# A fused two-block network in one launch: the opening stage rebuilt

**Profile.** The page is one execution under the profiler, slowest core; times in us unless marked ns, Lnnn a source line. Parts: engine busy times, 40 slices in busy tenths (PEclk is TensorE's granted clock), DMA queues, the critical chain, the costliest instruction groups (busy, mean ns, idle before and its releaser), DMA issues.

```text
span 2039.7 us, 33055 instructions
## 1 busy us (share of the span) xinstructions
PE 1927.6 (95%) x13867; PEld 1697.2 (83%) x13867; DVE 932.9 (46%) x1677; ACT 750.5 (37%) x1209; POOL 1113.1 (55%) x611
## 2 busy tenths in 40 slices
PE   6879999989999999999999999999999998989997
PEld 4558899987988689878777888888898997989997
DVE  7955441164555693662344111113557756363112
ACT  4333443233233722452323222222335526434443
POOL 6536777764344544344352444444368754777885
PEclk7779999999999999899998999999999999999999
DMA  7376788876213032212421323322255331555653
GB/s 162 117 259 218 262 285 270 278 247 218 80 46 107 14 114 73 63 32 93 144 93 62 104 78 109 103 80 85 90 159 156 110 109 32 179 167 165 183 179 101
DMA packets 299706, 276.72 MB, mean 136 GB/s; under 512 B 19771, under 2 KB 296773, under 8 KB 299301
## 3 DMA queue, kind: packets, MB, share of 16 engines
q1 hardware_dynamic: 297044, 271.43, 42.3%
q10 hardware_dynamic: 2192, 2.77, 0.4%
q0 software_dynamic: 320, 0.40, 0.1%
HBM read 266.70 MB, written 4.19 MB: 133 GB/s over the span
## 4 chain that ended last, share of the span: by engine, by line
PE 83%; DVE 8%; ACT 3%; POOL 2%; issue 2%; DMA 2%; SPq 1%; DVEq 0%; ACTq 0%; POOLq 0%
PE gb L2490 18%; PE gb L2492 17%; PE gb L2491 17%; PE gb L1443 4%; PE gb L1445 4%; PE gb L1444 4%; PE gb L1667 3%; PE gb L1669 3%; PE gb L1668 3%; PE mb L649 2%; POOL wl L2478 2%; PE mb L1175 1%; ACT wh L799 1%; PE mb L1242 1%; DMA raw<-in_w_ada 1%
## 5 line engine op out<-in xcount | busy, mean ns | idle before, releaser
L2478 POOL TENSOR_TENSOR wl<-raw,wh 128x1024 fp32r<-128x1024 f32 (+3 forms) x452 | 980.9, 2188 | 836.5 <-ACT wh L799 836.3
L799 ACT CAST wh<-raw 128x1024 fp32r<-128x1024 f32 (+3 forms) x452 | 418.9, 938 | 738.4 <-PE gb L2492 357.1
L2490 PE MATMUL gb<-xh,wh 128*128 128x256 f32 (+1 forms) x1856 | 604.3, 326 | 16.5 <-DVE xl L1125 6.7
L2491 PE MATMUL gb<-xl,wh 128*128 128x256 f32 (+1 forms) x1856 | 599.9, 323 | 0.0
L2492 PE MATMUL gb<-xh,wl 128*128 128x256 f32 (+1 forms) x1856 | 599.6, 323 | 0.0
L2490 PEld LDWEIGHTS gb<-xh,wh 128*128 128x128 f32 x1856 | 352.3, 190 | 55.5 <-issue 14.9
L2492 PEld LDWEIGHTS gb<-xh,wl 128*128 128x128 f32 x1856 | 352.2, 190 | 27.7
L2491 PEld LDWEIGHTS gb<-xl,wh 128*128 128x128 f32 x1856 | 352.4, 190 | 27.2
L1443 PE MATMUL gb<-wh,xh 128*128 128x256 f32 x608 | 174.7, 287 | 1.4 <-POOL wl L2478 1.3
L1444 PE MATMUL gb<-wh,xl 128*128 128x256 f32 x608 | 172.9, 284 | 0.0
L1445 PE MATMUL gb<-wl,xh 128*128 128x256 f32 x608 | 172.8, 284 | 0.0
(11 more groups left out here) (460 smaller groups left out, 2924.0 us busy)
## 6 DMA issues: line engine op xcount, KB each, us to landing
raw<-in_w_in SPq DMA_DIRECT2D x62, 1024.0 KB, 5.3
raw<-in_w_ada SPq DMA_DIRECT2D x48, 1024.0 KB, 6.7
raw<-in_w_ffn SPq DMA_DIRECT2D x44, 1024.0 KB, 5.1
raw<-in_mlp_w SPq DMA_DIRECT2D x32, 1024.0 KB, 5.2
raw<-in_w_ffn SPq DMA_DIRECT2D x16, 768.0 KB, 4.6
raw<-in_w_ffn SPq DMA_DIRECT2D x16, 640.0 KB, 4.2
raw<-in_ssm_w_glu SPq DMA_DIRECT2D x8, 1024.0 KB, 6.3
raw<-in_w_out SPq DMA_DIRECT2D x8, 1024.0 KB, 5.1
```

The source lines that it names most:

```text
L799: nc.scalar.copy(split_half(wh, p, j, h), raw_half(p, it, j, h)).then_inc(hi_ready, 1)
L2478: nc.gpsimd.tensor_tensor(split_half(wl, p, j, h), raw_half(p, it, j, h), split_half(wh, p, j, h).bitcast(F32), ALU.subtract)\
L2490: nc.tensor.matmul(o, H[:, k, :], XH, start=st, stop=False)
L2491: nc.tensor.matmul(o, H[:, k, :], XL, start=False, stop=False)
```

**Timings so far.**

| what | value |
|---|---|
| median of three runs | 2043.73 us |
| profiled execution | 2041.48 us, span 2039.7 us |
| PE, DVE, ACT, POOL busy | 95%, 46%, 37%, 55% |
| F group 0 on DVE | 30.2 to 38.9 us; the next ones begin at 41.6, 50.4 and about 59 us |
| one pair on PE (two transposes, eight products) | 1.19 us at 42 to 66 us, 0.72 us at 67 to 77 us |
| last V copied by ACT | 79.1 us |
| lags K finished on PE, copied by ACT | 94.7 us, 95.8 us |
| states S finished on DVE | 98.9 us |
| E group 3 on DVE | 99.1 to 106.4 us |
| one Y step in the steady part | 2.2 us |
| PE busy, 145 to 186 us | 41.0 of 41 us |
| first adaptive load issued | 42.2 us |

**Reference program.**

```python
def s5_mixer(u, lam_re, lam_im, log_dt, b_re, b_im, c_re, c_im, d_skip, w_glu):
    ug = uf.reshape(bsz, seqlen, SSM_GROUPS, SSM_GROUP)      # 64 groups of 16, 256 tokens
    dt = jnp.exp(log_dt.astype(f32))[:, None]
    mag = jnp.exp(lr * dt)
    ab_re = mag * jnp.cos(li * dt)
    ab_im = mag * jnp.sin(li * dt)
    ...
    bu_re = jnp.einsum('blgh,gph->blgp', ug, bb_re)
    bu_im = jnp.einsum('blgh,gph->blgp', ug, bb_im)
    ...
    _, _, xs_re, xs_im = lax.associative_scan(combine, (a_re, a_im, bu_re, bu_im), axis=1)
    y = (jnp.einsum('blgp,ghp->blgh', xs_re, c_re.astype(f32))
         - jnp.einsum('blgp,ghp->blgh', xs_im, c_im.astype(f32)))
    y = y.reshape(bsz, seqlen, D_MODEL) + d_skip.astype(f32) * uf
    y = jax.nn.gelu(y).astype(u.dtype)
    a, g = jnp.split(y @ w_glu, 2, axis=-1)
    return a * jax.nn.sigmoid(g)

# second block, per layer
mod_x = (silu_c @ w_ada[l] + b_ada[l])[:, None, :]
mod_c = silu_cc @ w_ada[l] + b_ada[l]
```

**Modification.** DVE makes F group 0 right after Bb, from a temporary in SBUF, ahead of the reciprocal root. 32 products of ones, instead of 5, are issued before the transposes of x; nothing reads them. The row factors' product goes ahead of the transposes of C. The pairs use three banks in turn, and V's fourth group reuses a bank. The first half of the K products goes before the last eight pairs; K is made, copied and shifted in two halves, and ACT issues the shifts. The first three adaptive blocks stand before pairs 8, 16 and 24, the other nine between the K and the Y products. E group 3 is made in two halves inside the first two Y steps. Y and the gated value live in PSUM; the first splits of the GLU weights begin at tile 3 instead of 5.

Its core (smaller hunks are left out):

```diff
--- before.py
+++ after.py
         def layer_T(l):
@@ -613,12 +612,13 @@
                     return
                 sp.dma_start(rawv(g % RING, p.kts[j], p.cols), p.src(it, j)).then_inc(landed[g % RING], 16)
 
-        def toep_dma(sp):
-
-            sp.wait_ge(s_Kc, 2)
+        def toep_dma(act, i):
+
+            act.wait_ge(s_Kc, 2 * (i + 1))
+            here = slice(32 * i, 32 * i + 32)
             for j in range(CH - 1):
                 low = GH * (CH - 1 - j)
-                sp.dma_start(toep[low:P, j, :, :], toep[0:P - low, CH - 1, :, :]).then_inc(s_T, 16)
+                act.dma_start(toep[low:P, j, here, :], toep[0:P - low, CH - 1, here, :]).then_inc(s_T[i], 16)
 
         def in_two(g):
 
...
@@ -2252,6 +2268,24 @@
             act.wait_ge(s_xt, 1)
             nc.scalar.copy(x[:, :, 0:SEQ], gb[:, :, :].rearrange("p b (k t) -> p (b k) t", k=2)).then_inc(s_x1, 1)
 
+            def copy_lags(i):
+
+                act.wait_ge(s_K, i + 1)
+                lags = toep[:, CH - 1, :, :].rearrange("p (q b) h -> p b q h", b=2)
+                for b in range(2):
+                    nc.scalar.copy(lags[:, b, 16 * i:16 * i + 16, :],
+                                   lag_view(i, b).rearrange("p (q h) -> p q h", h=GH))\
+                        .then_inc(s_Kc, 1)
+                toep_dma(act, i)
+
+            def turn_lags(i):
+
+                act.wait_ge(s_KT, i + 1)
+                banks = ((mb[:, 1, :], mb[:, 3, :]), (gb[:, 1, :], gb[:, 2, :]))[i]
+                for b in range(2):
+                    ins = nc.scalar.copy(KT[:, 2 * i:2 * i + 2, b, :], banks[b].rearrange("p (r n) -> p r n", r=2))
+                ins.then_inc(s_KTc, 1)
+
             def f_row_zero(r):
...
+            f_row_zero(0)
+            f_row_zero(1)
+            act.wait_ge(s_fp5, 1)
+            nc.scalar.copy(fac[:, :], gb[:, 3, 0:NCH]).then_inc(s_fac, 1)
             act.wait_ge(s_ct5, 1)
             act.wait_ge(s_vz, 3)
             nc.scalar.copy(Ct[:, 0, :, 0:GH], gb[:, 1, :].rearrange("p (q h) -> p q h", h=GH)).then_inc(s_Ctc, 1)
             nc.scalar.mul(Ct[:, 1, :, 0:GH], gb[:, 2, :].rearrange("p (q h) -> p q h", h=GH), -1.0).then_inc(s_Ctc, 1)
-            act.wait_ge(s_fp5, 1)
-            nc.scalar.copy(fac[:, :], gb[:, 3, 0:NCH]).then_inc(s_fac, 1)
-
-            f_row_zero(0)
-            f_row_zero(1)
...
             for q in range(PAIRS):
+                if q == 4:
+                    silu_tanh()
+                if q in (12, 20):
+                    f_row_zero(2 + (q - 12) // 8)
+                if q == 24:
+                    turn_lags(0)
                 act.wait_ge(s_w1t, q + 1)
                 if q >= 4:
                     act.wait_ge(s_w1u, q - 3)
-                nc.scalar.copy(w1[:, q % 4, :, :], gb[:, 1 + q % 2, 0:256].rearrange("p (r m) -> p r m", r=2))\
+                nc.scalar.copy(w1[:, q % 4, :, :], turn_bank(q)[:, 0:256].rearrange("p (r m) -> p r m", r=2))\
                     .then_inc(s_w1, 1)
                 if q % 8 == 0 and q:
                     v_copy(q // 8 - 1)
             v_copy(3)
-            for i, banks in enumerate((gb[:, 1:3, :], mb[:, 2:4, :])):
-                act.wait_ge(s_KT, i + 1)
-                nc.scalar.copy(KT[:, 2 * i:2 * i + 2, :, :], banks.rearrange("p b (r n) -> p r b n", r=2))\
-                    .then_inc(s_KTc, 1)
-            act.wait_ge(s_K, 1)
-            lags = toep[:, CH - 1, :, :].rearrange("p (q b) h -> p b q h", b=2)
-            for b in range(2):
-                nc.scalar.copy(lags[:, b, :, :], mb[:, b, :].rearrange("p (q h) -> p q h", h=GH)).then_inc(s_Kc, 1)
+            turn_lags(1)
+            copy_lags(0)
+            copy_lags(1)
+            ada_copy(act, 0)
...
-                if d == 5:
+                if d == 3:
                     act.wait_ge(s_E, 4)
                     act.wait_ge(s_S, 1)
-                if d > 4:
-                    for h in ((0, 1), (0,), (1,))[d - 5]:
-                        split_hi(act, (p_glu, 0, (0, 1, 1)[d - 5]), h)
+                if 3 <= d < 7:
+                    split_hi(act, (p_glu, 0, (d - 3) // 2), (d - 3) % 2)
...
-            warm(5, 3)
+            warm(32, 3)
             pe.wait_ge(s_xnat, 16)
...
+            pe.wait_ge(s_small, 32)
+            pe.wait_ge(s_chk, 1)
+            for a in range(2):
+                ins = nc.tensor.matmul(gb[:, 3, GH * a:GH * a + GH], const[:, REP:CHK], chk[:, a, :], start=True, stop=True)
+            ins.then_inc(s_fp5, 1)
...
             ins.then_inc(s_ct5, 1)
-            pe.wait_ge(s_small, 32)
-            pe.wait_ge(s_chk, 1)
-            for a in range(2):
-                ins = nc.tensor.matmul(gb[:, 3, GH * a:GH * a + GH], const[:, REP:CHK], chk[:, a, :], start=True, stop=True)
-            ins.then_inc(s_fp5, 1)
...
-                if q >= 2:
-                    pe.wait_ge(s_w1, q - 1)
+                if q == 2:
+                    pe.wait_ge(s_vc, 1)
+                if q >= 3:
+                    pe.wait_ge(s_w1, q - 2 if q < 26 else q - 1)
                 for ri in range(2):
-                    ins = nc.tensor.transpose(gb[:, 1 + q % 2, ri * P:ri * P + P],
-                                              Fg[q // 8][:, q % 8, ri, :, :], ident)
+                    ins = nc.tensor.transpose(turn_bank(q)[:, ri * P:ri * P + P], Fg[q // 8][:, q % 8, ri, :, :], ident)
...
-            pe.wait_ge(s_Uc, 1)
-            for q in range(PAIRS + 1):
-                if q < PAIRS:
-                    w1_transposes(q)
-                if q:
-                    v_products(q - 1)
-                if q in (8, 16, 24):
-                    if q == 8:
-                        pe.wait_ge(s_sc, 1)
-                    ada_block(pe, q // 8 - 1)
...
                 ins.then_inc(s_KT, 1)
+
+            def skip_products():
+                pe.wait_ge(s_KTc, 1)
+                pe.wait_ge(s_sk, 1)
+                for i in range(2):
+                    for b in range(2):
+                        nc.tensor.matmul(lag_view(i, b), ident[0:GH, :],
+                                         Db[:, 2 * i:2 * i + 2].rearrange("p k (q b) h -> p b k q h", b=2)[:, b],
+                                         start=(b == 0), stop=False)
...
-                        ins = nc.tensor.matmul(mb[:, b, o:o + 64], KT[:, r, b, P * h:P * h + P], pick,
-                                               start=False, stop=(i == 1 and blk == 3))
-                if i == 1:
-                    ins.then_inc(s_K, 1)
-
-            pe.wait_ge(s_Ctc, 2)
+                        ins = nc.tensor.matmul(lag_view(i, b)[:, o:o + 64], KT[:, r, b, P * h:P * h + P], pick,
+                                               start=False, stop=(blk == 3 and b == 1))
+                ins.then_inc(s_K, 1)
+
+            BEFORE = {8: (0,), 16: (1,), 24: (2,)}
+            pe.wait_ge(s_Uc, 1)
+            for q in range(PAIRS + 1):
+                for n in BEFORE.get(q, ()):
+                    if n == 0:
+                        pe.wait_ge(s_sc, 1)
+                    ada_block(pe, n)
+                if q == 24:
+                    pe.wait_ge(s_w1, 24)
+                    pe.wait_ge(s_Vc, 2)
+                    k_products(0)
+                if q < PAIRS:
+                    w1_transposes(q)
+                if q:
+                    v_products(q - 1)
             pe.wait_ge(s_w1, PAIRS)
-            k_products(0)
-            pe.wait_ge(s_Vc, 4)
             k_products(1)
-            pe.wait_ge(s_sk, 1)
-            for b in range(2):
-                nc.tensor.matmul(mb[:, b, :], ident[0:GH, :],
-                                 Db.rearrange("p k (q b) h -> p b k q h", b=2)[:, b], start=True, stop=False)
+            skip_products()
             k_back(0)
             k_back(1)
-            for n in range(3, 6):
+            for n in range(3, FIRST_ADA):
                 ada_block(pe, n)
 
...
@@ -2675,11 +2713,16 @@
                     pe.wait_ge(s_yv, d - 1)
                 if d % 2 == 0:
                     pe.wait_ge(s_E, d // 2 + 1)
+                if d % 4 == 0:
+                    pe.wait_ge(s_Kc, 4)
+                    pe.wait_ge(s_T[d // 4], 16 * (CH - 1))
...
+                if d == 0:
+                    pe.wait_ge(s_S, 1)
...
             for d in range(KD):
                 y_products(d)
-                if 6 + d < FIRST_ADA:
-                    ada_block(pe, 6 + d)
...
             dve.sem_inc(s_Bb, 1)
+            def outer(dst, r, low, ri, op):
+
+                q, J = slice(8 * r, 8 * r + 8), dst.shape[2]
+                shape = [P, 8, J, GH]
+                pj = [pw[:, 1:J + 1, k, q].rearrange("p j q -> p q j").unsqueeze(3).to_broadcast(shape) for k in range(2)]
+                lw = [low[:, k, q, 0:GH].unsqueeze(2).to_broadcast(shape) for k in range(2)]
+                tmp = tE[:, 0:8 * J * GH].rearrange("p (q j h) -> p q j h", q=8, h=GH)
+                D1.add(v.tensor_tensor(dst, pj[0], lw[ri], ALU.mult))
```

(152 more changed lines are left out.)

**Outcome.** Run time went up by 0.84%.

The changed kernel takes 2060.62 us (median of 4 runs) where the kernel before takes 2043.62 us (median of 4): ratio 1.0084, 95% interval 1.0067 to 1.0101. It is about 17 us slower. The profiled execution has a span of 2063.8 us.

The account below looks back on a forecast made before the run. No engine was taken to bound the first 139 us throughout, with F groups bounding the pairs; tables at 86, Y near 103 and GLU unbroken near 132 instead of 139.3 gave 7 us, hence 2037 us, range 2027 to 2046.

Parts of the forecast that it names:

- F group 0 early makes room for a copy of U 5 us earlier: Early DVE chain: F group 0 fills idle time before 27 us, so U's copy, at 39.12, could run about 5 us earlier.
- The 27 added unread products keep PE until about 34 us: PE before transposing x: 54 x 0.43 = 23 us added, PE free near 34 us, 9 us later than now.
- Faster transposes give back 4 us: PE's transposes before U: run faster, give back 4 us, so U comes at about 42, like before.
- The pairs then run at the full clock, 0.72 us each: PE's pairs: full clock instead of 0.50, 0.72 us each instead of 1.19; V ready only 1 to 2 us earlier.
- not at 86: End of the lags on PE: the forecast put the tables at 86 us instead of 94.7.
- Y starts near 103 us, 17 us after the tables: First Y product: nine adaptive blocks ahead, five waiting for loads, so Y starts near 103 us instead of 108.48.
- 18 us of transfers: Loads ahead of Y: 5 MB of adaptive blocks beside 1.8 MB of shuffles, about 18 us.
- From Y to the unbroken GLU stream 29 us: Y stage to GLU: Y near 103 us, GLU unbroken near 132 instead of 139.3, 7 us gained.
- Its two terms: Y stage: E group 3 adds 7.4 us; missing adaptive blocks and earlier weight splits give back 5 to 8.
- The rest of the change helps: Whole change up to GLU: net gain of 7 us, the kernel faster with chance 0.65.
- Nothing is lost later: After GLU's start: nothing of the 7 us is lost later, as PE is nearly full from there.
- The rival named in the forecast: First stage: unread products push the chain, adaptive loads hold Y until 113, giving 2049 us; slower had chance 0.09.

**Why the prediction was wrong.**

The forecast was 2037 us, faster; the kernel takes 2060.62 us, 17 us slower than before.

The main cause is the place of the adaptive blocks. Twelve of them open the ring of four load slots; nine now stand in PE's order between the end of the lags (the convolution inside a chunk; 98.0 us) and the first Y product, where three stood before. Five of the nine wait for loads that can only leave as PE frees slots, and Y starts at 124.2 us instead of 108.5 us, 15 us after its states are ready (108.8 us). With blocks 6 to 11 put back between the Y products the kernel took 2048.61 us, as much as the kernel before on that chip (2048.82 us, ratio 1.0004). The kernel before with only these six blocks moved ahead of Y went from 2046.74 to 2058.17 us and started Y at 123.7 us. Changing only the banks that Y uses and the wait that went with them, which the first of these two kernels also did, left the loss nearly where it was (ratio 1.0075). The Trainium skill says of PE, in "TensorE: Matmul & The Clock Gate", Part 2, that matmuls stay in program order and only weight loads are pulled ahead. The trace agrees: PE waits 10.7 us in all for adaptive loads ahead of the first Y product, 7.0 of them after the states were ready.

Step by step:

- *F group 0 early makes room for a copy of U 5 us earlier.* Right: with only 5 unread products in the changed kernel the copy began at 34.4 us, 4.7 us earlier than before (39.1).
- *The 27 added unread products keep PE until about 34 us.* Right: until 33.2 us. They use up that lead, and are the second, smaller cause.
- *Faster transposes give back 4 us.* Too much: 1.4 us. The transposes of x took 1.9 us instead of 3.7, but those of the input took 4.9 instead of 4.6; the granted clock fell to 0.50 during them. U was copied from 41.3 us.
- *The pairs then run at the full clock, 0.72 us each.* This step failed. The granted clock was 0.50 from 41 to 72 us, a pair took 1.19 us as before, and PE stood 3.70 us for the first adaptive block, which began at 57.8 us instead of 51.5. The last V was copied at 89.0 us and not, as forecast, 1 to 2 us ahead of before's 79.1; the lags were done at 98.0 us and not at 86. What moved the lags was V: from the last V to the lags it took 9.0 us, about what 86 implied (15.6 before). With 5 unread products in place of 32 in the changed kernel the ratio to before fell from 1.0084 to 1.0033, and the lags were done at 91.9 us, so only half of the 12 us between 86 and 98 are due to the unread products; 32 unread products alone in the kernel before made it 4 us slower (ratio 1.0019).
- *Y starts near 103 us, 17 us after the tables.* This step failed most. The forecast had seen that nine blocks and five loads stand ahead of Y, but sized them too small: from the lags to Y it took 26.2 us. The first slot is free only when PE has used a block, at 99.96 us, and the last block begins 22.5 us later, where the forecast had 18 us of transfers. Of the 21 us between 103 and 124, 12 come from the late lags and 9 from this. And it set the sum against Y's 108.5 us of before alone. With its own V, 1 to 2 us ahead of 79.1, the states would have been ready near 98 us (the scan ended 19.7 us after the last V in both kernels), so in the forecast too the blocks and not the states held Y. With the blocks between the Y products in the changed kernel (32 unread products) Y came 8.8 us after the lags.
- *From Y to the unbroken GLU stream 29 us.* Right in size: 27.3 us (124.2 to 151.5). Its two terms (E group 3 inside Y, and the missing blocks with the earlier weight splits; the forecast counted seven blocks between the Y products, and there were six) were not measured apart.
- *The rest of the change helps.* Right, and hidden: with both losing parts undone the kernel took 2037.91 us against 2048.82, ratio 0.9951. All the rest, above all F group 0 early, lags and shuffles in halves, E group 3 inside Y and the earlier weight splits, is worth 10 us together (6 to 14 by the interval). How they share it was not measured.
- *Nothing is lost later.* Not so in the profiles. The changed kernel lags by 12.2 us in the middle of GLU (POOL's work on the 13th half block of weights begins at 179.4 instead of 167.2 us), by 14.9 us at 455 us and by 24.1 us at the end; the medians are 17 us apart. 4 us are added at one place in the first layer, where the clock differs. The windows there, before and then after:

```profile
460.00:470.00 10.00, 10.00 (x94) 7.57 (x94) 0.96 (x7) 2.95 (x4) 4.68 (x2) 0.80 0.49 144
470.00:480.00 10.00, 7.99 (x35) 6.16 (x34) 8.44 (x30) 4.36 (x9) 4.66 (x2) 0.86 1.06 372
```

```profile
475.00:485.00 10.00, 10.00 (x71) 6.88 (x71) 0.29 (x1) 2.55 (x3) 4.65 (x2) 0.50 0.22 66
485.00:495.00 10.00, 8.78 (x44) 7.62 (x45) 5.21 (x25) 2.28 (x3) 4.67 (x2) 0.67 1.08 376
```

PE does the same work there at 0.50 and 0.67 instead of 0.80 and 0.86. The new place of the blocks is not needed for this: the changed kernel with the blocks between the Y products has the same dip and falls back by 4.1 us between 455 and 593 us, from 2.1 to 6.2 us behind the kernel before. By the granted clocks PE runs at 1.2 GHz for 6.8 us there in the kernel before and for 17 us in both of the others. Why the length differs stays open.

The rival named in the forecast (unread products push the chain, adaptive loads hold Y, 2049 us) had the mechanism right and was given too little: it put Y at 113 us, and it started at 124.2.

**What to carry to other kernels.**

Work that waits for a load belongs between steps of the dependent chain, where the load hides behind other engines' work, and not in one block ahead of the chain's next step; with a ring of slots, ask when the slot is freed, not when the load could run. Filler products for the clock must end before the input lands, and are worth only what the clock then holds: here they ran 9 us too long, and the clock began to fall within 5 us of their end. When several edits are made together, a net loss can hide a gain: taking back two of the edits turned 17 us of loss into 10 us of gain.

**What the runs showed of the hardware.**

After more than 30 us of unbroken PE work, most of it unread products at the full 2.4 GHz, the granted clock fell to 1.2 GHz between 36 and 41 us, while PE was still busy 5.00 of 5 us, with 64 small transposes (32x32) and the products that follow. It stayed at 0.50 until about 72 us. The same fall came in the kernel before with 32 unread products: 1.00 until 34 us, 0.76 from 34 to 48, 0.55 from 48 to 66 us. A PE that the profile shows as busy was not enough to hold the clock. That the small transposes let it fall is not shown: in the kernel before it rose during the same 64 transposes (28.2 to 32.8 us), from the 0.50 of the transposes of x.

```profile
28.20:30.50 2.30, 2.30 (x32) 2.27 (x32) 1.60 (x10) 1.87 (x1) 0.00 (x0) 0.81 0.03 7
30.50:32.80 2.30, 2.30 (x37) 2.24 (x36) 2.20 (x6) 0.00 (x0) 0.00 (x0) 0.93 0.00 0
```

On loads: when PE frees several slots, one-megabyte loads come 2.72 us apart (385 GB/s), but the second of the five came 6.9 us after the first (107.7 to 114.6 us). The core moved 289 GB/s in that stretch, and 386 from 114.5 us on. The shuffles, issued from ACT's queue until 106.6 us, may have taken the difference; that was not tested.
